# Weaving the cached sequences' attention into the loop over head pairs of the first layer

## The chip, the cores and the metric

The kernel runs on one core of a Trainium2 chip. The metric is the device time of the core in microseconds, the median of a few runs.

## The reference, cut to what matters

One inference step of a two-layer encoder for two groups of requests that share the weights: one prompt of 512 frames, and 8 sequences of 16 new frames, each with a cache of 256 earlier frames. Width 1024. Layer one is stick-breaking attention with 16 heads of 64, layer two differential attention over a shared K/V. All data is float32. The part that the change touches, in layer one:

```python
q, k, v, g = jnp.split(jnp.dot(h, p['w_in_a'][i]), 4, axis=-1)
...
k_all = jnp.concatenate([caches[0][i], k], axis=1)   # cached sequences only
...
z = jnp.einsum('bqhd,bkhd->bhqk', q, k) * (SB_HEAD_DIM ** -0.5)
mask = k_pos[None, :] < q_pos[:, None]
log_beta = jax.nn.log_sigmoid(z)
log_stay = jnp.where(mask, jax.nn.log_sigmoid(-z), 0.0)
later = lax.cumsum(log_stay, axis=3, reverse=True) - log_stay
a = jnp.where(mask, jnp.exp(log_beta + later), 0.0)
o = jnp.einsum('bhqk,bkhd->bqhd', a, v)
...
y = jnp.dot(o.reshape(b, t, SB_WIDTH) * jax.nn.silu(g), p['w_out_a'][i])
```

The kernel computes a as sigmoid(z) times the running product of sigmoid(-z) over the later keys.

## The kernel before, in words

The engines' streams are written out by hand and joined by semaphores: PE multiplies and transposes, ACT (ScalarE) does sigmoids and reads of PSUM, DVE (VectorE) scans and products, POOL small copies, SP issues the DMAs. 640 frames lie in five tiles of 128, the last one holding the 8 sequences' new frames. Large products run as three matmuls of split operands (`parts`, L1497 to L1499). PSUM has 8 banks.

Three stages of the first layer matter here.

The pair loop: 8 pairs of heads (`pair_a`). A pair has 8 units `UNITS`, two heads by four query tiles, widest first: units 0 and 1 have 512 keys, 2 and 3 have 384, 4 and 5 256, 6 and 7 128. A unit is: scores on PE (L1660) and the mask (L1663) into one of banks 0 to 3; two sigmoids on ACT (`sig`, L787 and L788) into `beta` and `stay`, a ring of four units; a backward scan (`scan`, L1233) and a product (`mul`, L1240) on DVE; one to four transposes on PE (`turn_a`, L1671) into bank 4 or 5; their read on ACT (`read_at`, L795) into `AT`. Ahead of `sig` for the unit four later, ACT waits until this unit is turned, and in its stream that `sig` stands before this unit's `read_at`. Beside every unit PE does an eighth of the gate projection of the pair (`gate`, six matmuls of 320 columns into bank 7), whose weights are split by ACT (`g_high`, L773) and DVE (`g_low`, L1224). At the end of a pair `values_a` (L1679) multiplies with v into bank 6, and DVE reads it (L1255).

The cached sequences (`sample_a`), 8 steps, after the pair loop: 16 transposes turn the cached keys (`turn_k`, L1708) into banks 0 and 1, read by ACT (L827) and DVE (L1275); POOL places the new keys and queries (`stage_new`, L622); two groups of four scores and a mask (L1719, L1722) into banks 2 and 3; sigmoids (L834, L835), scan (L1283) and product (L1288); six transposes into banks 4 and 5 (L1743), read by ACT (L846, L847); 24 value products (L1757) into bank 6; a read (L854), two transposes into bank 7 (L1730) and DVE's picking out of the own head (`take_o`, L1296). SP loads per sequence 1 MB of keys and 1 MB of values and, from the output in HBM, the new values.

The way out: ACT splits the first output weights (`w_high`, L687), applies `silu` to the gate (L838, with a table load); DVE multiplies (L1320); ACT and DVE split the result (`h_high` L692, `h_low` L1080); PE projects with `w_out_a` (L1497).

`HEAD` is an offset that semaphores get at the start so that waits in loops stay positive. `arena` is the one buffer in which most tiles lie.

## Time and profile before

| | us |
|---|---|
| median of 3 runs | 984.73 (984.24 to 985.5) |
| profiled execution, own time | 985.42 |
| its span, first to last instruction | 983.6 |
| PE busy | 897.2 (91%) |
| DVE busy | 471.0 (48%) |
| ACT busy | 412.3 (42%) |
| PE's share of the chain that ended last | 81% |
| mean granted TensorE clock, share of full speed | 0.962 |

All times in rows count from the start of the span. The ends of matmuls are modelled: a block of four transposes is listed with 0.6 us though the next instruction can start 0.11 us after each, so what a block costs PE is read from start to start, not from its listed length. A row of several merged instructions has "x4" or so behind it; a float32 product is two records.

### The profile page before, as it was taken

Reading aid. Unit: us, or ns where it says so; the run is one execution under the profiler, and the core shown is the slowest. Engines: PE = TensorE matmul, PEld = TensorE weight load, DVE = VectorE, ACT = ScalarE, POOL = GpSimd, SP = SyncE. Lnnn points to the kernel's source line nnn. Section 1 sums busy time; section 2 is a strip of 40 time slices with the busy share of each in tenths; the row PEclk is TensorE's granted clock in tenths of the full one; section 3 lists DMA queues with packets and bytes.
Section 4 is the critical chain, followed back from the end, with each engine's and each line's share of the span. In section 5 each row is a group of like instructions: output and inputs, shape, how many; then the busy total and the mean of one; then the engine's idle time right before and its main releaser. Section 6 shows DMA issues by size and latency. Waiting matters only on the chain.

```text
span 983.6 us, 15384 instructions
## 1 busy us (share of the span) xinstructions
PE 897.2 (91%) x5704; PEld 679.7 (69%) x5704; DVE 471.0 (48%) x844; ACT 412.3 (42%) x889; POOL 38.3 (4%) x73
## 2 busy tenths in 40 slices
PE   2899999989989999899895899999989999888995
PEld 1576666767757777655684788888868887765784
DVE  0543233212167777456624824243356565466824
ACT  3421112102156666355526622142246666456623
POOL 0000000000000000111002000000000000110002
PEclk8799999979989999999898899999999999999898
DMA  9945654565510111397323122524211021487422
GB/s 338 335 161 184 229 196 169 168 230 177 170 46 24 43 65 44 116 342 256 122 85 133 40 90 70 195 76 169 70 38 44 23 86 44 138 301 244 178 82 108
DMA packets 71724, 138.47 MB, mean 141 GB/s; under 512 B 4593, under 2 KB 22257, under 8 KB 71537
## 3 DMA queue, kind: packets, MB, share of 16 engines
q1 hardware_dynamic: 68976, 127.15, 38.0%
q0 software_dynamic: 2688, 10.49, 2.8%
q8 instruction: 42, 0.69, 0.3%
q14 instruction: 18, 0.14, 0.1%
HBM read 121.37 MB, written 16.25 MB: 140 GB/s over the span
## 4 chain that ended last, share of the span: by engine, by line
PE 81%; ACT 5%; DVE 5%; DMA 4%; issue 3%; SPq 1%; POOL 0%; ACTq 0%; DVEq 0%
PE bank L1497 19%; PE bank L1499 18%; PE bank L1498 18%; PE bank L1556 3%; PE bank L1538 3%; PE bank L1794 2%; PE bank L1660 2%; PE bank L1708 2%; PE bank L1679 2%; PE bank L1810 2%; PE bank L1671 2%; PE bank L1719 1%; PE bank L1511 1%; DMA subs<-in_subln_b 1%; PE bank L1757 1%
## 5 line engine op out<-in xcount | busy, mean ns | idle before, releaser
L1497 PE MATMUL bank<-w_parts,h_parts 128*128 128x512 f32 x640 | 258.3, 404 | 7.3 <-DVE h_parts L1080 3.7
L1499 PE MATMUL bank<-w_parts,h_parts 128*128 128x512 f32 x640 | 252.0, 394 | 0.0
L1498 PE MATMUL bank<-w_parts,h_parts 128*128 128x512 f32 x640 | 251.9, 394 | 0.0
L687 ACT ACTIVATE w_parts<-arena 128x1024 fp32r<-128x1024 f32 x64 | 67.4, 1054 | 214.2 <-PE bank L1499 190.9
L1497 PEld LDWEIGHTS bank<-w_parts,h_parts 128*128 128x128 f32 x640 | 121.9, 190 | 44.5 <-issue 14.1
L1074 DVE TENSOR_TENSOR w_parts<-arena,w_parts 128x1024 fp32r<-128x1024 f32 x64 | 78.3, 1223 | 130.8 <-ACT w_parts L687 130.2
L1499 PEld LDWEIGHTS bank<-w_parts,h_parts 128*128 128x128 f32 x640 | 121.6, 190 | 26.3
L1498 PEld LDWEIGHTS bank<-w_parts,h_parts 128*128 128x128 f32 x640 | 122.1, 191 | 23.7
L1497 PE MATMUL bank<-h_parts,w_parts 128*128 128x320 f32 x256 | 90.0, 351 | 1.5 <-ACT arena L777 0.8
L1499 PE MATMUL bank<-h_parts,w_parts 128*128 128x320 f32 x256 | 79.5, 311 | 0.0
L1498 PE MATMUL bank<-h_parts,w_parts 128*128 128x320 f32 x256 | 79.3, 310 | 0.0
L1556 PE MATMUL bank<-const,arena 128*128 128x128 f32 x280 | 46.0, 310 | 20.6 <-DVE arena L1030 12.5
L1233 DVE TENSOR_TENSOR_SCAN arena<-arena 128x511 f32<-128x511 f32 (+3 forms) x64 | 52.4, 818 | 24.9 <-ACT arena L788 24.9
L1556 PEld LDWEIGHTS bank<-const,arena 128*128 128x128 f32 x280 | 38.0, 161 | 32.2 <-issue 16.7
L1497 PEld LDWEIGHTS bank<-h_parts,w_parts 128*128 128x128 f32 x256 | 49.0, 191 | 3.1 <-issue 1.7
L1498 PEld LDWEIGHTS bank<-h_parts,w_parts 128*128 128x128 f32 x256 | 48.9, 191 | 0.0
L1499 PEld LDWEIGHTS bank<-h_parts,w_parts 128*128 128x128 f32 x256 | 48.3, 189 | 0.0
L1708 PE MATMUL bank<-const,arena 128*128 128x128 f32 x256 | 37.0, 283 | 11.1 <-ACT arena L827 5.3
L721 ACT ACTIVATE arena<-bank 128x512 f32<-128x512 f32 x36 | 21.5, 597 | 60.9 <-PE bank L1499 60.7
L787 ACT ACTIVATE arena<-bank 128x512 f32<-128x512 f32 (+3 forms) x64 | 28.4, 443 | 40.3 <-PE bank L1671 40.0
L1708 PEld LDWEIGHTS bank<-const,arena 128*128 128x128 f32 x256 | 27.1, 141 | 20.6 <-ACT arena L827 9.1
L1080 DVE TENSOR_TENSOR h_parts<-arena,h_parts 128x640 fp32r<-128x640 f32 (+1 forms) x40 | 31.2, 794 | 21.2 <-ACT h_parts L692 20.7
(157 smaller groups left out, 1161.8 us busy)
## 6 DMA issues: line engine op xcount, KB each, us to landing
arena<-in_w_in_a SPq DMA_DIRECT2D x32, 512.0 KB, 5.7
arena<-in_mod_w_b SPq DMA_DIRECT2D x24, 512.0 KB, 4.6
arena<-in_mod_w_a SPq DMA_DIRECT2D x4, 2048.0 KB, 15.2
arena<-in_mod_w_kv SPq DMA_DIRECT2D x16, 512.0 KB, 5.2
arena<-in_cache_a_k SPq DMA_DIRECT2D x8, 1024.0 KB, 6.4
arena<-in_cache_a_v SPq DMA_DIRECT2D x8, 1024.0 KB, 5.5
arena<-in_w_kv_b SPq DMA_DIRECT2D x16, 512.0 KB, 3.7
arena<-in_w_in_b SPq DMA_DIRECT2D x16, 512.0 KB, 3.9
```

Of the source, the lines that this page charges most:

```text
L687: nc.scalar.activation(whl[:, n % 2, 0, :], wraw[n % 2], ACT.Copy).then_inc(s_whi, 1)
L721: nc.scalar.activation(dst_of[kind][:, t, NC * (c % 2):NC * (c % 2 + 1)], ps[t][:, :], ACT.Copy).then_inc(s_pjA, 1)
L787: nc.scalar.activation(beta[:, u % 4, 0:w], ps[u % 4][:, 0:w], ACT.Sigmoid, scale=SCALE)
L1074: nc.vector.tensor_tensor(whl[:, n % 2, 1, :], wraw[n % 2], whl[:, n % 2, 0, :].bitcast(F32), ALU.subtract)\
L1080: nc.vector.tensor_tensor(hlo[:, k, n], h_src[name][:, k, n], hhi[:, k, n].bitcast(F32), ALU.subtract)\
L1233: nc.vector.tensor_tensor_scan(ex[:, u % 2, 0:w - 1][:, ::-1], st, st, 1.0, ALU.mult, ALU.bypass)\
L1497: mm(out, ah, wh, start=start, stop=False)
L1498: mm(out, ah, wl, start=False, stop=False)
L1499: return mm(out, al, wh, start=False, stop=stop)
L1538: last = mm(ps[5][32 * j:32 * j + 32, :], cT[:, 2 * s + kk, :], mraw[b][:, kk, :], start=s == 0, stop=s == SL - 1, skip_group_check=True)
L1556: last = tp(ps[uses[n][1]][:, P * b:P * (b + 1)], src[:, t, P * f:P * (f + 1)], ident)
L1708: last = tp(ps[c % 2][:, PAST * a + P * k:PAST * a + P * (k + 1)], kcs[b][:, k, P * (2 * c + a):P * (2 * c + a + 1)], ident)
```

## The change

The stage over the cached sequences is gone. Its work is cut in 16 halves (a sequence and 8 of its 16 heads), and half n is done inside the pair loop, whose 64 units are now steps G = 0 to 63 (8 more steps finish). Within the four steps from G = 4n: in phase 0 the keys are turned in two blocks (K0 read by ACT, K1 by DVE); in phase 1 the scores Z; in phase 2 sigmoids and scan; and for the half before, in phase 1 the turn S of its weights, in phase 2 its values W, in phase 3 the turn O of its output. All turned blocks, T of the prompt and K0, K1, S, O, take banks 4 and 5 by turns in the order of one list, and a block waits until the block two places before it is read. V (the values of a pair), Z and W share bank 6. V of pair p is now done in step 0 of pair p+1, behind two scores. The gate's six matmuls of a step are cut in two threes, between which K1, S or O stand.

Further: the scan writes over its input, so `ex` and `sex` are gone, and the product reads it one column on; `AT` is packed in 13 blocks; the cache tiles hold 512 columns instead of 1024 and lie in other places; all loops of this stage are written out; `silu` and the table load stand behind the last O; the reload of x is issued behind the last O; the first gate weights are loaded before the caches, three pairs ahead. Nothing is changed outside this stage but names and where `read_k` is defined.

```diff
-        AT = cut(KN, 0, h=2, j=NT, q=NC)
-        beta, stay, ex = cut(X, 0, b=4, n=NC), cut(X, 8, b=4, n=NC), cut(X, 16, b=2, n=NC)
+        AT = cut(KN, 0, h=2, b=13, n=P)
+        beta, stay = cut(X, 0, b=4, n=NC), cut(X, 8, b=4, n=NC)
         pr, wT = cut(KN, 0, b=2, c=2, n=NC), cut(KN, 8, b=2, n=NC)
 
...
+        UNS = 2 * NSEQ
+        turned, mids = [], []
+        for G in range(8 * PAIRS + 8):
+            n, ph = divmod(G, 4)
+            if G < 8 * PAIRS:
+                turned.append(("T", G, "act"))
+            if ph == 0 and n < UNS:
+                turned += [("K0", n, "act"), ("K1", n, "dve")]
+            if ph == 1 and 0 < n <= UNS:
+                turned.append(("S", n - 1, "act"))
+            if ph == 3 and 0 < n <= UNS:
+                turned.append(("O", n - 1, "dve"))
+            if G % 8 == 0 and 0 < G <= 8 * PAIRS:
+                mids.append(("V", G // 8 - 1, "dve"))
+            if ph == 1 and n < UNS:
+                mids.append(("Z", n, "act"))
+            if ph == 2 and 0 < n <= UNS:
+                mids.append(("W", n - 1, "act"))
...
+        def wait_turned_read(eng, k):
+            e = turned[k][2]
+            eng.wait_ge({"act": a_tA, "dve": a_tV}[e], sum(t[2] == e for t in turned[:k + 1]))
...
+        def turned_bank(kind, arg):
+            return ps[4 + turned_at[kind, arg] % 2]
...
+            sp.wait_ge(s_mdone, len(tasks))
+            load_k(0)
+            load_k(1)
+            load_v(0)
+            load_v(1)
+            sp.wait_ge(s_stored["av"], 32)
+            load_vnew(0)
+            sp.wait_ge(s_glo[0], HEAD + 1)
+            gate_weights(0, 2)
+            for p in range(PAIRS):
+                for n in (2 * p, 2 * p + 1):
+                    if n + 2 < UNS:
+                        load_k(n + 2)
+                    if n % 2 == 0 and p + 3 < PAIRS:
+                        sp.wait_ge(s_glo[0], HEAD + p + 2)
+                        gate_weights(0, p + 3)
+                    if n >= 1:
+                        load_vnew(n)
+                    if n >= 1 and n + 1 < UNS:
+                        load_v(n + 1)
...
+            for n in range(UNS):
...
+                if n:
+                    pool.wait_ge(a_o, mids_count("Z", n - 1))
...
+                for c, (dst, src) in enumerate(copies):
+                    nc.gpsimd.tensor_copy(dst, src).then_inc(c_q, 1)
+                    pool.wait_ge(c_q, 3 * n + c + 1)
...
+            def read_k0(n):
+                act.wait_ge(a_t, turned_count("K0", n))
+                if n:
+                    act.wait_ge(a_o, mids_count("Z", n - 1))
+                nc.scalar.activation(ktc[:, 0:2, 0:PAST], turned_bank("K0", n)[:, :].rearrange("p (a n) -> p a n", a=2),
+                                     ACT.Copy).then_inc(a_tA, 1)
+            def sig_s(n):
+                act.wait_ge(a_o, mids_count("Z", n))
+                if n:
+                    act.wait_ge(a_t, turned_count("S", n - 1))
+                nc.scalar.activation(sbeta, ps[6][:, 0:KEYS], ACT.Sigmoid, scale=SCALE)
+                nc.scalar.activation(sstay, ps[6][:, 0:KEYS], ACT.Sigmoid, scale=-SCALE).then_inc(a_oA, 1)
+            def read_sat(n):
+                bank = turned_bank("S", n)
+                act.wait_ge(a_t, turned_count("S", n))
+                if n:
+                    act.wait_ge(a_o, mids_count("W", n - 1))
...
+            def read_so(n):
+                act.wait_ge(a_o, mids_count("W", n))
+                if n:
+                    act.wait_ge(a_t, turned_count("O", n - 1))
+                nc.scalar.activation(so, ps[6][:, 0:P], ACT.Copy).then_inc(a_oA, 1)
...
+            for G in range(8 * PAIRS + 8):
+                p, u = divmod(G, 8)
+                n, ph = divmod(G, 4)
+                if ph == 2 and n < UNS:
+                    sig_s(n)
+                if ph == 3 and 0 < n <= UNS:
+                    read_so(n - 1)
+                if G + 4 < 8 * PAIRS:
+                    sig((G + 4) // 8, (G + 4) % 8)
+                if p < PAIRS:
+                    read_at(p, u)
+                if ph == 0 and n < UNS:
+                    read_k0(n)
+                if ph == 1 and 0 < n <= UNS:
+                    read_sat(n - 1)
+                if u == 0 and p + 1 < PAIRS:
+                    g_high(0, p + 1, (p + 1) % 2)
+                if u in (3, 7) and p < PAIRS:
+                    read_g(0, p, u // 4)
...
+            act.wait_ge(a_t, len(turned))
+            silu(0)
+            silu(1)
...
-                nc.vector.tensor_tensor_scan(ex[:, u % 2, 0:w - 1][:, ::-1], st, st, 1.0, ALU.mult, ALU.bypass)\
-                    .then_inc(a_ex, 1)
+                nc.vector.tensor_tensor_scan(st, st, st, 1.0, ALU.mult, ALU.bypass).then_inc(a_ex, 1)
...
+            def read_k1(n):
+                dve.wait_ge(a_t, turned_count("K1", n))
+                if n:
+                    dve.wait_ge(a_o, mids_count("Z", n - 1))
+                nc.vector.tensor_copy(ktc[:, 2:4, 0:PAST], turned_bank("K1", n)[:, :].rearrange("p (a n) -> p a n", a=2))\
+                    .then_inc(a_tV, 1)
+            def scan_s(n):
+                dve.wait_ge(a_oA, sum(t[2] == "act" for t in mids[:mids_count("Z", n)]))
+                st = sstay[:, KEYS - 1:0:-1]
+                nc.vector.tensor_tensor_scan(st, st, st, 1.0, ALU.mult, ALU.bypass).then_inc(c_ex, 1)
+                dve.wait_ge(c_ex, n + 1)
+                nc.vector.tensor_tensor(sbeta[:, 0:KEYS - 1], sbeta[:, 0:KEYS - 1], sstay[:, 1:KEYS], ALU.mult)\
+                    .then_inc(c_mul, 1)
+            def take_o(n):
...
+            for G in range(8 * PAIRS + 8):
+                p, u = divmod(G, 8)
+                n, ph = divmod(G, 4)
+                if ph == 1 and n < UNS:
+                    read_k1(n)
+                if G + 4 < 8 * PAIRS:
+                    scan((G + 4) // 8, (G + 4) % 8)
+                    mul((G + 4) // 8, (G + 4) % 8)
+                if u == 0 and 0 < p <= PAIRS:
+                    read_v(p - 1)
+                if u == 1 and p + 1 < PAIRS:
+                    g_low(0, p + 1, (p + 1) % 2)
+                if ph == 2 and n < UNS:
+                    scan_s(n)
+                if ph == 3 and 0 < n <= UNS:
+                    take_o(n - 1)
...
+            def turn_bank(kind, arg):
+                k = turned_at[kind, arg]
+                if k >= 2:
+                    wait_turned_read(pe, k - 2)
+                return turned_bank(kind, arg)
...
+            def turn_k_a(n, half):
+                bank = turn_bank(f"K{half}", n)
+                pe.wait_ge(c_k[n % 2], 16 * (n // 2 + 1))
+                for a in range(2):
+                    for k in range(PK):
+                        last = tp(bank[:, PAST * a + P * k:PAST * a + P * (k + 1)],
+                                  kc[n % 2][:, k, P * (2 * half + a):P * (2 * half + a + 1)], ident)
+                last.then_inc(a_t, 1)
+            def scores_new(n):
+                bank = mid_bank("Z", n)
+                wait_turned_read(pe, turned_at["K0", n])
+                wait_turned_read(pe, turned_at["K1", n])
+                pe.wait_ge(c_q, 3 * n + 3)
...
+                mm(bank[:, PAST:KEYS], identb, mask_new, start=False, stop=True, skip_group_check=True).then_inc(a_o, 1)
+            def turn_new(n):
+                bank = turn_bank("S", n)
+                pe.wait_ge(c_mul, n + 1)
...
+                last.then_inc(a_t, 1)
+            def values_new(n):
...
+            def turn_new_o(n):
+                bank = turn_bank("O", n)
+                wait_mids_read(pe, mids_at["W", n])
+                tp(bank[:, 0:P], so, ident).then_inc(a_t, 1)
+            scores_a(0)
+            scores_a(2)
             for idx in range(len(HALVES[1])):
                 turn("q2a", idx)
             wait_stage_read(pe, "q2a")
-            for p in range(PAIRS):
-                pair_a(p, p % 2, p + 1 < PAIRS)
+            pe.wait_ge(s_zero, 1)
+            for G in range(8 * PAIRS + 8):
+                p, u = divmod(G, 8)
+                n, ph = divmod(G, 4)
+                if u % 2 == 0 and G + 4 < 8 * PAIRS:
+                    scores_a(G + 4)
+                if u == 0 and 0 < p <= PAIRS:
+                    values_a(p - 1)
+                if p < PAIRS:
+                    turn_a(G)
+                if ph == 0 and n < UNS:
+                    turn_k_a(n, 0)
+                if p < PAIRS:
+                    gate(0, p, p % 2, u, (0,))
+                if ph == 0 and n < UNS:
+                    turn_k_a(n, 1)
+                if ph == 1 and 0 < n <= UNS:
+                    turn_new(n - 1)
+                if ph == 3 and 0 < n <= UNS:
+                    turn_new_o(n - 1)
+                if p < PAIRS:
+                    gate(0, p, p % 2, u, (1,))
+                if ph == 1 and n < UNS:
+                    scores_new(n)
+                if ph == 2 and 0 < n <= UNS:
+                    values_new(n - 1)
```

## Rows read from the trace of the kernel before

**Rows 1.** Busy us (instructions) of PE, PEld, DVE, ACT, POOL; PEclk, DMA share, GB/s.

```profile
285.30:409.70 124.40, 121.43 (x852) 91.96 (x853) 88.93 (x139) 77.65 (x207) 0.02 (x1) 1.00 0.12 39
...
409.70:470.00 60.30, 51.91 (x720) 32.54 (x720) 33.69 (x64) 34.46 (x92) 10.99 (x25) 1.00 0.88 310
...
474.00:476.00 2.00, 2.00 (x6) 1.51 (x6) 2.00 (x3) 1.49 (x3) 0.00 (x0) 0.50 0.11 19
```

**Rows 2.** Timeline (start us, us, engine, line, operation), the first turned block of the pair loop.

```profile
286.04 0.61 PE L1671 MATMUL bank<-const,arena 128*128 128x128 f32 x4
```

**Rows 3.** Chain that ended last in order of time (start us, us, what), first output projection.

```profile
473.15 0.76 PE bank L1497
```

**Rows 4.** Timeline of pair 3, first half, with the values of pair 2 ahead of it.

```profile
330.05 2.38 PE L1679 MATMUL bank<-arena 128*64 128x512 f32 x16 [0.26 <-ACT arena L795]
...
332.36 0.70 PE L1660 MATMUL bank<-arena 64*128 64x256 f32 x4
...
333.11 0.61 PE L1671 MATMUL bank<-const,arena 128*128 128x128 f32 x4
...
334.10 0.38 ACT L788 ACTIVATE arena<-bank 128x256 f32<-128x256 f32 x1
...
334.36 0.61 ACT L795 ACTIVATE arena<-bank 128x512 f32<-128x512 f32 x1
...
334.43 0.60 PE L1671 MATMUL bank<-const,arena 128*128 128x128 f32 x4
...
335.84 0.49 PE L1660 MATMUL bank<-arena 64*128 64x128 f32 x4
```

**Rows 5.** Timeline of pair 3, second half.

```profile
338.91 1.13 PE L1660 MATMUL bank<-arena 64*128 64x512 f32 x4
...
340.10 0.39 PE L1671 MATMUL bank<-const,arena 128*128 128x128 f32 x2
...
340.52 0.60 ACT L787 ACTIVATE arena<-bank 128x512 f32<-128x512 f32 x1 [0.96 <-PE bank L1671]
...
341.01 0.59 ACT L788 ACTIVATE arena<-bank 128x512 f32<-128x512 f32 x1
...
341.49 0.39 ACT L795 ACTIVATE arena<-bank 128x256 f32<-128x256 f32 x1
...
341.73 1.22 DVE L1233 TENSOR_TENSOR_SCAN arena<-arena 128x511 f32<-128x511 f32 x1 [1.64 <-ACT arena L788]
...
342.98 0.69 DVE L1240 TENSOR_TENSOR arena<-arena 128x511 f32<-128x511 f32 x1
```

**Rows 6.** Timeline of one step over the cached sequences: scores, then values.

```profile
427.24 0.67 PE L1719 MATMUL bank<-arena 128*32 128x272 f32 x8
...
427.95 1.92 PE L1757 MATMUL bank<-arena 128*32 128x128 f32 x48
```

**Rows 7.** Groups of instructions by line and shape, pair loop and cached sequences.

```profile
L1275 DVE COPY arena<-bank 128x512 f32<-128x512 f32 x16 | 11.1, 691 | 11.0 <-PE bank L1708 11.0
```

**Rows 8.** Timeline of the end of the sequences' stage.

```profile
464.44 1.05 ACT L687 ACTIVATE w_parts<-arena 128x1024 fp32r<-128x1024 f32 x1
...
466.36 1.28 ACT L838 ACT_TABLE_LOAD   x1
...
467.66 1.36 ACT L838 ACTIVATE arena<-arena 128x640 f32<-128x640 f32 x2
...
468.93 0.36 ACT L854 ACTIVATE arena<-bank 128x256 f32<-128x256 f32 x1
...
470.44 0.83 DVE L1320 TENSOR_TENSOR arena<-arena 128x640 f32<-128x640 f32 x1
...
471.30 0.74 ACT L692 ACTIVATE h_parts<-arena 128x640 fp32r<-128x640 f32 x1 [2.01 <-DVE arena L1320]
```

**Rows 9.** One line's instructions: count, ns min/median/max, first and last start, form.

```profile
L1283 DVE TENSOR_TENSOR_SCAN arena<-arena x16: 722/730/842, 414.6 to 463.0; 128x271 f32<-128x271 f32 x16
```

**Rows 10.** DMA issues of the page: out<-in, engine, count, KB each, median us to landing.

```profile
arena<-in_w_in_a SPq DMA_DIRECT2D x32, 512.0 KB, 5.7
```

More of the change, by code:

```diff
@@ new lines, in take_o @@
+            def take_o(n):
+                bank, s_, four = turned_bank("O", n), n // 2, slice(4 * (n % 2), 4 * (n % 2) + 4)
+                dve.wait_ge(a_t, turned_count("O", n))
+                for h in range(2):
+                    rows = slice(HD * h, HD * (h + 1))
+                    own = bank[rows, 0:P].rearrange("p (a n) -> p a n", a=4)[:, :, NEW * h:NEW * (h + 1)]
+                    ins = nc.vector.tensor_copy(qT[rows, four, SEQ + NEW * s_:SEQ + NEW * (s_ + 1)], own)
+                ins.then_inc(a_tV, 1)
@@ L1315, in _ @@
             w_low(SL * YA)
-            take_o(NSEQ - 1)
-            dve.wait_ge(c_od, HEAD + NSEQ)
+            dve.wait_ge(a_tV, sum(t[2] == "dve" for t in turned))
+            dve.wait_ge(a_oV, PAIRS)
             for k in range(KT):
@@ L1677, in values_a @@
                 for j in range(NT):
                     for h in range(2):
-                        last = mm(ps[6][HD * h:HD * (h + 1), P * j:SEQ], v[:, j, P * p + HD * h:P * p + HD * (h + 1)],
-                                  AT[:, h, j, P * j:SEQ], start=j == 0, stop=True, skip_group_check=True)
-                last.then_inc(a_av, 1)
-            def pair_a(p, b, more):
-                for u in range(8):
-                    if u % 2 == 0 and u < 4:
-                        scores_a(p, 2 + u // 2)
-                    elif u % 2 == 0 and more:
-                        scores_a(p + 1, u // 2 - 2)
-                    turn_a(p, u)
-                    gate(0, p, b, u)
-                values_a(p)
@@ new lines, in scores_new @@
+            def scores_new(n):
[3 more added lines that the diff above has]
+                pe.wait_ge(c_q, 3 * n + 3)
+                for j in range(4):
+                    mm(bank[32 * j:32 * j + 32, 0:KEYS], qb[:, j, :], ktc[:, j, :], start=True, stop=True,
+                       skip_group_check=True)
+                mm(bank[:, PAST:KEYS], identb, mask_new, start=False, stop=True, skip_group_check=True).then_inc(a_o, 1)
```

396 lines of the change are left out of this document (137 added, 259 removed).

## The prediction, made before the changed kernel was run

> **What bounds the kernel now.** I read first the busy time by stretches, because a mean over the kernel hides the stage that changes. In the pair loop PE is busy 121.4 of 124.4 us, DVE 88.9 and ACT 77.7; over the cached sequences PE is still busy 51.9 of 60.3 us, with the DMA engines at 0.88 of their time and 310 GB/s [rows 1]. So the second stage looks bound by memory and handovers, but only some 8 us of it are free of PE. Then the timeline of one pair: what PE does from start to start, and when ACT and DVE hand back what PE's next block waits for [rows 4, 5]. The stage to be compared starts with the first turned block at 286.04 and ends with the first output projection at 473.15: 187.1 us [rows 2, 3]. A pair lasts (333.11 - 286.04) / 3 = 15.69 us [rows 2, 4]. The span is 983.6 us, the execution's own time 985.42, the median of the runs 984.73.
>
> **PE's work, moved but not removed.** A transpose costs 0.11 us (0.61 for four against 0.39 for two [rows 4, 5]). From one block of four to the next it is 1.32 us [rows 4], so the gate's six matmuls cost 0.88, a half of them 0.44. A score block behind a gate starts 0.09 late: 334.43 + 1.32 = 335.75, it starts at 335.84 [rows 4]. One half sequence then costs PE: K0 and K1 8 x 0.11 = 0.88; S 0.33; O 0.11; Z 0.71 (427.24 to 427.95) + 0.09 = 0.80; W 1.92 / 2 + 0.09 = 1.05 [rows 6]. Sum 3.17 us, 6.34 a pair. Bounds: 2.9 without the late starts and with Z at its listed 0.67, 3.5 if every switch from gate to transposes and back costs 0.1 where the gate is cut in two. I take 3.17, since in 1.32 us transposes and gate leave no such gap. Of the pair of before, the wait for the last read ahead of V goes: it is 0.26 by its row [rows 4], 0.4 counted from where the gate's last matmul could have been followed. V now stands behind the next pair's scores (0.75 us, 332.36 to 333.11), which cover the read. PE's work is 15.69 - 0.41 + 6.34 = 21.6 us a pair, 173.0 for eight. DVE gets per pair two copies of K1 (0.69 each [rows 7]), two scans and products (0.73 [rows 9] and about 0.46), and four small copies, some 5 us on top of 11.1 (88.9 / 8 [rows 1]); ACT about 4.6 on 9.7. Neither fills 21.6 us, so neither bounds by its sum. Order does.
>
> **The waits that the new order makes.** K1 is two places behind T(G) in the list, so it takes T(G)'s bank and waits for `read_at(G)`. ACT does that only behind `sig(G+4)`, which itself starts when T(G) is turned. In the trace, from T's start to the end of that read: 334.36 + 0.61 - 333.11 = 1.86 us in the first half of a pair and 341.49 + 0.39 - 340.10 = 1.78 in the second [rows 4, 5]; with 0.05 to hand over, K1 can start at 1.91 and 1.83. PE is there after T, K0 and half a gate: 0.44 + 0.44 + 0.44 = 1.32, and 0.22 + 0.88 = 1.10. Waits: 0.59 and 0.73 us. Behind K1 stand the half gate, the next T, and all else of PE; nothing can pass.
>
> S is two places behind K1 and waits for DVE's copy of K1, which stands in DVE's stream at phase 1, behind `scan` and `mul` of G+4. Second half: those start when the sigmoids are through, and the product ends at 342.98 + 0.69 - 340.10 = 3.57 us after T's start [rows 5]; the copy (0.69) ends at 4.26. PE reaches S at 1.83 + K1 0.44 + gate 0.44 + T 0.22 + gate 0.44 = 3.37. Wait 0.94. First half: sigmoids through at 334.10 + 0.38 - 333.11 = 1.37 [rows 4], scan and product of 255 columns about 1.2 (rows 5 have 1.91 for 511), V's read 0.69, K1's copy 0.69: 4.0; PE is there at 1.91 + 4 x 0.44 = 3.67. Wait 0.33. So 2.6 us a pair, 20.7 for eight. Bounds: 0 if ACT and DVE turn out ahead of PE everywhere, and 3.6 a pair if the in-place scan (a scan that writes what it reads is not in the trace; the product does so already at 0.69) or further blocks add 1 us. Where I looked for further waits there is room: the weights for T come four steps ahead; W needs the sigmoids of Z, over 1.4 us after Z, with two scores, T and a gate between; O needs a read of 0.36 us [rows 8] behind T and a half gate; K0 needs DVE's picking of O, which in the second half ends only 0.1 us or so before V and T let PE come to K0. That last is the thinnest.
>
> **Both ends of the loop.** Pair 0 has no S, W, O in its first half (-1.5, and the wait -0.3); the last pair has no scores of a next one: 0.75, 1.19 [rows 4, 5] and one between them, with three late starts -3.2, and its last K1 and S don't wait (-1.7). After V(7) the last half comes bare: S 0.33, 0.9 to read it, W 1.0, its read 0.3 with handovers: 2.6 us to the end of that read. Then ACT does the split of weights (1.05), the table load (1.28) and `silu` (0.68), DVE the product (0.83), ACT 0.74, DVE 0.83, with 0.5 of handovers: 5.9 [rows 8]. Before, table load and two `silu` lay beside the last values and it was 473.15 - (468.93 + 0.36) = 3.9 [rows 3, 8]. DVE's `w_low` fits beside the table load.
>
> **The DMAs.** SP no longer waits for the end of the loop to load caches. A half is 0.5 MB of keys and 0.5 MB of values in some 12 us, 90 GB/s where 310 were reached [rows 1]; a load of 0.5 MB with the same 2 KB rows lands in 5.7 us [rows 10], and SP issues each six or more steps ahead of its use. In SP's stream the gate weights wait for `g_low` one step later than the key load ahead of them, so no queue is held. The first keys are issued once the modulation is done, before 276, and used after 286. Cost 0, and 0 to 2 us for the reload of x, now issued behind the loop and ahead of the third piece of output weights; two pieces are in place by then and cover it. Packing `AT` and writing the loops out: 0, bounds -2 and +1.
>
> **A port.** A scan of 271 columns took 722 to 842 ns beside POOL's copies [rows 9]; 48 copies now run beside the prompt's scans. The Trainium skill ("SBUF — State Buffer", on the shared port pair) says that a DVE operation with two SBUF inputs and a GpSimd operation that reads SBUF exclude each other for a whole instruction. The row agrees in kind: 0.12 us at most. POOL starts right behind Z, where DVE's next waited-for result is two steps away, so I price it at 0. If all 48 copies lay on the path it would be 48 x 0.12 = 5.8 us.
>
> **The sum.** 173.0 + 20.7 - 2.0 (waits absent at the ends) - 4.7 (work absent) + 2.6 + 5.9 = 195.5 us against 187.1: +8.4. Own time 985.42 + 8.4 = 993.8; the profiled execution lay 0.7 over the median, so 993.1. TensorE stays at its upper level in the loop (1.00 now in both stretches, with gaps of the same size) and restarts at 0.50 after the tail, as before [rows 1]; that costs both alike.
>
> **The rivals.**
> - The woven work meets no wait: PE's queue simply fills. Then the 18.7 us of waits are gone: 985.4 + 8.4 - 18.7 = 975.1, by the median 974. For it: PE waits only 3 us in 124 in the loop of before [rows 1]. Against: there the bank's former block was two units back with a gate between. It turns faster when the waits are under 10.3 us in all, 1.3 a pair.
> - Only K1 waits, and DVE's copy comes in time: S's 8.9 us (10.2 less 1.3 at the ends) go, 984.
> - The waits are there and more join (K0 behind the picking of O, W behind the sigmoids, scan in place slower, POOL): 1 us a pair more, 1001. It takes over if DVE falls behind by more than the 0.1 us of slack before K0.
> - The change does not do what it says, and the caches come late: the first steps wait for keys. 0.5 MB at a time leaves no room for it; I give it nothing of its own.
>
> **How the numbers follow.** Forecast, waits of 1.6 to 3.2 us a pair: 993, chance 0.58, own range 988 to 998. No waits or few: 0.24. K1 only: 0.11. More waits: 0.07. Within 0.2% is 2 us either way, what a measurement here can tell. Faster 0.25, same 0.10, slower 0.65. Range 976 to 1001.
>
> **What would show it.** In the changed trace: a pair lasts 24.2 us; PE waits before K1 for ACT's read of T about 0.6 and 0.7 us, and before S for DVE's copy of K1 about 0.3 and 0.9, once per four steps each; no DMA releases anything in the loop; V is not waited for; first output matmul some 195 us after the first T, with 5.9 us between the last read and it. I am wrong if the pair lasts 22 us, or if the gate's cut adds work, or if K0 or W waits.

## The result: 5.6 us slower, and the profile after

The changed kernel takes 989.78 us (median of 18 runs, 987.42 to 997.89) against 984.21 (18 runs, 982.06 to 988.07) beside it on the same chip: 1.0072, 95% interval 1.0055 to 1.0089. The forecast was 993.0 in a range of 976 to 1001, on the side of slower.

| | before | after |
|---|---|---|
| median, us | 984.21 | 989.78 |
| profiled execution, its span | 985.42, 983.6 | 987.42, 985.6 |
| first T | 286.04 | 279.68 |
| first output matmul | 473.15 | 477.13 |
| the stage between them | 187.1 | 197.5 |
| from there to the end of the span | 510.5 | 508.5 |
| PE busy | 897.2 | 895.2 |

The profiled pair differs by 2.0 us only, and the table says where: -6.4 ahead of the stage, +10.3 in it, -2.0 behind it. The first of these is not in the code that was changed; the section on the 6 us ahead of the loop comes to it. Whether the last belongs to the change is not shown: from the first output matmul to the end the traces of the woven loop take 508.0 to 511.0 us, those of the loop of before 510.1 to 510.8. The stretches of after are, from the start of a pair to the next, the whole stage, and a stretch far ahead of it (columns as in [rows 1]):

```profile
302.23:326.62 24.39, 22.63 (x200) 15.54 (x200) 16.40 (x28) 14.30 (x39) 2.10 (x6) 1.00 0.35 112
279.65:477.13 197.48, 177.99 (x1569) 123.24 (x1569) 127.94 (x221) 115.65 (x310) 16.77 (x47) 0.99 0.32 104
200.00:206.00 6.00, 6.00 (x32) 4.11 (x33) 0.95 (x4) 1.06 (x1) 0.00 (x0) 1.00 1.03 415
```

A pair lasts 24.39 us where 15.69 was, with the two halves of a sequence in it; PE is listed as busy for 22.63 of it and idle for 1.76. The clock is granted in full. Before, PE was busy 97.6% of the loop [rows 1]; now 92.8%. The timeline of one pair after, its first half (T, K0, K1, T of the next step, S, Z; ACT's and DVE's rows are those that the starts hang on; the gate's matmuls and other rows between these are left out; an idle time and its releaser stand in square brackets):

```profile
350.95 0.66 PE L1721 MATMUL bank<-const,arena 128*128 128x128 f32 x4
351.44 0.60 PE L1739 MATMUL bank<-const,arena 128*128 128x128 f32 x4
...
352.24 0.60 ACT L848 ACTIVATE arena<-bank 128x512 f32<-128x512 f32 x1
352.90 0.66 PE L1739 MATMUL bank<-const,arena 128*128 128x128 f32 x4 [0.42 <-ACT arena L848]
353.84 0.60 PE L1721 MATMUL bank<-const,arena 128*128 128x128 f32 x4
354.18 0.68 DVE L1296 COPY arena<-bank 128x512 f32<-128x512 f32 x1
354.92 0.55 PE L1758 MATMUL bank<-const,arena 128*128 128x128 f32 x3
355.83 0.67 PE L1749 MATMUL bank<-arena 128*32 128x272 f32 x8
```

and its second half:

```profile
361.98 0.39 PE L1721 MATMUL bank<-const,arena 128*128 128x128 f32 x2
362.21 0.60 PE L1739 MATMUL bank<-const,arena 128*128 128x128 f32 x4
363.44 0.39 ACT L848 ACTIVATE arena<-bank 128x256 f32<-128x256 f32 x1
363.58 1.22 DVE L1284 TENSOR_TENSOR_SCAN arena<-arena 128x511 f32<-128x511 f32 x1 [2.03 <-ACT arena L841]
363.88 0.66 PE L1739 MATMUL bank<-const,arena 128*128 128x128 f32 x4 [0.64 <-ACT arena L848]
...
365.57 0.69 DVE L1296 COPY arena<-bank 128x512 f32<-128x512 f32 x1
366.31 0.55 PE L1758 MATMUL bank<-const,arena 128*128 128x128 f32 x3 [0.67 <-DVE arena L1296]
```

Read it by starts: K1 starts 1.95 and 1.90 us after T, right behind the end of ACT's read of T (352.24 + 0.60 = 352.84; 363.44 + 0.39 = 363.83). S starts 3.97 and 4.33 us after T, right behind DVE's copy of K1, which stands behind that scan and product. No other wait of PE in the loop recurs in every half; no DMA releases one.

How long the waits are has to be read from the starts too. A gate matmul is listed with 0.31 us though the next one starts 0.15 later, so the idle time behind it is listed 0.16 short: K1's 0.42 counts from 352.48, while T, K0 and half a gate at their costs (0.44 us each) would have let it start at 351.44 + 0.88 = 352.32. From there K1 waits 0.58 us, and 363.88 - 363.09 = 0.79 in the second half. S could have started at 353.84 + 0.88 = 354.72 and at 364.82 + 0.66 = 365.48: it waits 0.20, which no row lists, and 0.83. That is 2.40 us a pair, against 1.73 in square brackets, and leaves 21.99 of work. (The prediction counts V's wait the same way, 0.4 where the row has 0.26.) The listed waits of PE in the loop (us in total, times, longest):

```profile
PE bank L1739 <- ACT arena L848: 7.8, 15, 0.6
...
PE bank L1758 <- DVE arena L1296: 4.6, 7, 0.7
```

K1's wait is listed in 15 halves, that of S in 7, those with the wide scan ahead of the copy. The end of the stage (last read of values, first output matmul):

```profile
471.02 0.28 ACT L877 ACTIVATE arena<-bank 128x128 f32<-128x128 f32 x1 [1.16 <-PE bank L1770]
...
477.13 0.77 PE L1533 MATMUL bank<-w_parts,h_parts 128*128 128x512 f32 x1 [5.39 <-DVE h_parts L1132]
```

From the end of that read to the matmul: 5.83 us, against 3.9 before [rows 3, 8].

### The profile page after: what moved, and what is told of

Read it like the earlier page. It is cut to its first block, busy times and chain, and to the rows that moved or that the text cites. A ratio compares the mean times of both kernels' runs of the same rounds, so it can differ in the third digit from the quotient of the medians.

```text
span 985.6 us, 15073 instructions
## 1 busy us (share of the span) xinstructions
PE 895.2 (91%) x5704; PEld 673.6 (68%) x5704; DVE 474.5 (48%) x860; ACT 414.1 (42%) x897; POOL 44.8 (5%) x97
## 4 chain that ended last, share of the span: by engine, by line
PE 82%; DVE 6%; ACT 5%; issue 4%; DMA 2%; SPq 1%; POOL 0%; ACTq 0%; DVEq 0%
PE bank L1533 19%; PE bank L1534 18%; PE bank L1535 18%; PE bank L1592 3%; PE bank L1574 3%; PE bank L1697 2%; PE bank L1854 2%; PE bank L1721 2%; PE bank L1730 2%; PE bank L1870 2%; PE bank L1770 2%; DMA subs<-in_subln_b 1%; PE bank L1547 1%; DVE arena L1284 1%; PE bank L1749 1%
## 5 line engine op out<-in xcount | busy, mean ns | idle before, releaser
L1533 PE MATMUL bank<-h_parts,w_parts 128*128 128x320 f32 x256 | 93.4, 365 | 1.2 <-ACT arena L829 0.5
L1535 PE MATMUL bank<-h_parts,w_parts 128*128 128x320 f32 x256 | 79.2, 309 | 0.0
L1534 PE MATMUL bank<-h_parts,w_parts 128*128 128x320 f32 x256 | 79.1, 309 | 0.0
L1592 PE MATMUL bank<-const,arena 128*128 128x128 f32 x280 | 44.6, 302 | 23.1 <-DVE arena L1082 12.7
L1592 PEld LDWEIGHTS bank<-const,arena 128*128 128x128 f32 x280 | 36.1, 155 | 34.8 <-issue 16.8
L744 ACT ACTIVATE h_parts<-arena 128x640 fp32r<-128x640 f32 (+1 forms) x40 | 27.8, 712 | 25.4 <-PE bank L1535 14.2
L1168 DVE COPY arena<-bank 128x512 f32<-128x512 f32 x24 | 16.4, 690 | 40.8 <-PE bank L1535 40.8
```

The lines of the kernel that those rows point to most:

```text
L744: nc.scalar.activation(hhi[:, k, n], h_src[name][:, k, n], ACT.Copy).then_inc(s_hhi, 1)
L1533: mm(out, ah, wh, start=start, stop=False)
L1534: mm(out, ah, wl, start=False, stop=False)
L1535: return mm(out, al, wh, start=False, stop=stop)
L1592: last = tp(ps[uses[n][1]][:, P * b:P * (b + 1)], src[:, t, P * f:P * (f + 1)], ident)
```

## Are the waits what it costs? Three kernels that move one read or two

The theory: K1 waits since ACT does the sigmoids of the step four later ahead of its read of T, and S waits since DVE does that step's scan and product ahead of its copy of K1. Each order can be turned by itself, with no wait taken away. The first edit, on ACT:

```diff
+                if p < PAIRS and ph == 0:
+                    read_at(p, u)
                 if G + 4 < 8 * PAIRS:
                     sig((G + 4) // 8, (G + 4) % 8)
-                if p < PAIRS:
+                if p < PAIRS and ph:
                     read_at(p, u)
```

> Changed kernel with one edit: in phase 0 ACT reads T(G) before the two sigmoids of G+4, not after. Theory (K1 waits for that read, and S waits for DVE's copy of K1 behind the scan and product): K1's wait of 0.6 and 0.7 us goes, but the sigmoids, and with them scan, product and K1 copy, end 0.4 to 0.6 us later, and S now waits 1.5 and 2.0 us. The last wait in the chain is S's, so the pair gets longer, not shorter: 24.4 to about 25.3 us, the kernel 7 us slower than the changed one, about 996. Rival 1 (only the wait for K1 matters): a pair shrinks by 1.3 us, the kernel by 10 us to about 979. Rival 2 (work, not waits, makes the pair long): no change from 989.

Measured: 991.63 us (6 runs), 1.0077 of before (1.0058 to 1.0096); the pair lasts 25.04. K1 waits no more, S waits more, and the pair gets longer as expected (to 25.3), since the sigmoids now come later and with them scan, product and copy. K1, then S, in the halves of one pair:

```profile
303.13 0.63 PE L1741 MATMUL bank<-const,arena 128*128 128x128 f32 x4
...
306.16 0.55 PE L1760 MATMUL bank<-const,arena 128*128 128x128 f32 x3 [0.92 <-DVE arena L1298]
...
314.33 0.60 PE L1741 MATMUL bank<-const,arena 128*128 128x128 f32 x4
...
317.77 0.55 PE L1760 MATMUL bank<-const,arena 128*128 128x128 f32 x3 [1.34 <-DVE arena L1298]
```

From start to start, against after, K1 comes 0.58 + 0.79 = 1.37 earlier behind the block ahead of it and S 0.94 + 0.72 = 1.66 later; T of the next step, which takes the bank of K0, comes 0.07 + 0.29 later, behind ACT's read of K0. That makes the 0.65 by which the pair grew.

The second edit, on DVE alone:

```diff
-                if ph == 1 and n < UNS:
+                if ph == 0 and n < UNS:
                     read_k1(n)
                 if G + 4 < 8 * PAIRS:
                     scan((G + 4) // 8, (G + 4) % 8)
```

> Changed kernel with one edit: DVE copies K1 in phase 0 ahead of the scan and product of G+4, not in phase 1 behind them. Theory: S's wait (0.3 and 0.9 us a pair) goes, K1's stays: a pair 24.4 to 23.1 us, the kernel 9 us faster than the changed one, about 980, i.e. 4 us faster than before. Rival 1 (only K1's wait matters): no change, 989. Rival 2 (DVE is short of time, another wait comes in its place, at K0 for the picking of O or at T): under 3 us gained.

Measured: 984.79 us (12 runs, 982.39 to 992.5), 1.0017 (0.9996 to 1.0039), no difference from before by the median; the pair lasts 23.66, 0.73 less than in after. S waits no more, K1 still does. K1, then S:

```profile
301.63 0.66 PE L1739 MATMUL bank<-const,arena 128*128 128x128 f32 x4 [0.42 <-ACT arena L848]
...
303.45 0.49 PE L1758 MATMUL bank<-const,arena 128*128 128x128 f32 x3
304.73 0.67 PE L1749 MATMUL bank<-arena 128*32 128x272 f32 x8 [0.36 <-DVE arena L1319]
...
312.77 0.66 PE L1739 MATMUL bank<-const,arena 128*128 128x128 f32 x4 [0.63 <-ACT arena L848]
...
314.37 0.49 PE L1758 MATMUL bank<-const,arena 128*128 128x128 f32 x3
```

It is less than the 1.3 expected: the gaps before S shrink by 0.20 + 0.82 = 1.02 us, and in the first half Z now comes 0.37 later, behind DVE's read of V. The median hides two groups of times, seven from 982.4 to 985.5 and five from 988.8 to 992.5. The trace is one of the lower, and its stage, 192.4 us, is still 5.3 longer than that of before; the section on the 6 us ahead of the loop tells what makes the groups.

Both edits together:

> Changed kernel with both edits of the two runs before. Theory: no block of PE waits in the loop; a pair is its work, 21.8 us (21.6 to 22.0); the kernel 19 us faster than the changed one, about 970, i.e. 14 us faster than before. Rival (the cut gate and the switches between kinds of blocks add work): a pair stays at 23 us or more without any wait in the rows, 979 or more.

Measured: 972.62 us (5 runs), 0.9882 (0.9867 to 0.9897): 11.6 us faster than before and some 17 faster than the change as made. The pair lasts 22.60. The same starts (T, K0, K1, T, S, Z), with ACT's read of K0, and of the second half K1, T and S:

```profile
322.41 0.66 PE L1723 MATMUL bank<-const,arena 128*128 128x128 f32 x4
322.90 0.60 PE L1741 MATMUL bank<-const,arena 128*128 128x128 f32 x4
323.78 0.63 PE L1741 MATMUL bank<-const,arena 128*128 128x128 f32 x4
324.12 0.62 ACT L855 ACTIVATE arena<-bank 128x512 f32<-128x512 f32 x1
324.79 0.66 PE L1723 MATMUL bank<-const,arena 128*128 128x128 f32 x4
325.73 0.49 PE L1760 MATMUL bank<-const,arena 128*128 128x128 f32 x3
326.84 0.67 PE L1751 MATMUL bank<-arena 128*32 128x272 f32 x8 [0.18 <-DVE arena L1321]
...
334.10 0.60 PE L1741 MATMUL bank<-const,arena 128*128 128x128 f32 x4
...
335.32 0.44 PE L1723 MATMUL bank<-const,arena 128*128 128x128 f32 x2 [0.18 <-ACT arena L855]
...
336.04 0.49 PE L1760 MATMUL bank<-const,arena 128*128 128x128 f32 x3
```

K1 stands 1.37 us after T instead of 1.95 and S 3.32 instead of 3.97. The pair gains 24.39 - 22.60 = 1.79 us. From start to start the gaps before K1 shrink by 0.58 + 0.79 and those before S by 0.14 + 0.77, 2.28 in all; 0.49 comes back, since T of the next step now waits for ACT's read of K0 (324.12 + 0.62 = 324.74, then T) and comes 0.07 + 0.28 later, and Z 0.20 later in the first half and 0.06 earlier in the second. So the waits before K1 and S are real and cost their length, less what the next bank takes back. The pair is 0.8 longer than the 21.8 expected, because the expectation left out those two waits: at T and Z they come to 0.13 + 0.34 + 0.25 = 0.7 us against the costs of the blocks ahead, and without them it would last 21.9. The rival that PE simply fills is refuted for the order of the change and nearly true for this one.

In the stage the two edits give 197.45 - 184.62 = 12.8 us. Against before (187.1) the stage is 2.5 us shorter, not 11.6: the first T stands at 278.97 here and at 286.04 in the trace of before. Those 7 us are the matter of the section on the 6 us.

## Does the cut of the gate add work or hide a wait?

The changed kernel, with the six gate matmuls in one piece:

```diff
-                    gate(0, p, p % 2, u, (0,))
+                    gate(0, p, p % 2, u)
...
-                if p < PAIRS:
-                    gate(0, p, p % 2, u, (1,))
```

> The changed kernel with the six gate matmuls of a step in one piece ahead of K1, S and O, as before the change. My theory (K1 and S wait for ACT and DVE; the half gate that now stands behind them would fill that wait): K1 and S start at the same time after T, PE has 0.44 us less to do behind each, so up to 0.9 us a half, bounded by waits of 0.6 to 0.7 each: pair 24.4 to some 23.3, kernel 7 to 9 us faster than the changed one, 981 to 983 where that is 989.8. Rival 1 (the cut itself adds work, since every switch from gate to turns and back costs something): the same direction, but the waits before K1 and S stay at 0.6 and the work shrinks. Rival 2 (the waits are modelled shadows, PE is bound by its work): no change, 989.

Measured: 987.06 us (12 runs, 979.7 to 989.37), 1.0009 (0.9985 to 1.0033); the pair lasts 23.48, 0.91 less than after. The first half of a pair (T, K0, K1, T):

```profile
331.08 0.66 PE L1721 MATMUL bank<-const,arena 128*128 128x128 f32 x4
331.58 0.60 PE L1739 MATMUL bank<-const,arena 128*128 128x128 f32 x4
333.04 0.65 PE L1739 MATMUL bank<-const,arena 128*128 128x128 f32 x4
333.53 0.66 PE L1721 MATMUL bank<-const,arena 128*128 128x128 f32 x4
```

K1 starts 1.96 us after T as it did in after (1.95), with no wait listed: the other half of the gate now fills it, and T of the next step starts 0.49 behind K1 instead of 0.94. In the second half K1 keeps a wait of 0.20 and S one of 0.62. S starts 3.97 and 4.33 us after T, to the hundredth as in after. The saving is that of a filled wait, 0.9 expected: the half of the gate that stood behind S now lies ahead of a start that doesn't move. It is no evidence of a price of the cut itself. That price has to be read where PE waits in neither order, around O: from T to the next scores after takes 1.48 and 1.26 us in the two halves, with the gate whole it is 1.46 and 1.25. So the cut adds 0.02 us there at most. What the new blocks add is a late start behind gate matmuls, cut or whole: in after T of the next step starts 0.06 late (352.90 + 0.88 = 353.78 against 353.84) and Z 0.05 beyond the 0.09 that the sum has for it (354.92 + 0.33 + 0.44 + 0.09 = 355.78 against 355.83). The median of this kernel is some 5 us above what the pair promises (989.8 less eight times 0.91), for a reason outside the stage (the section after the next).

## The side edits cost nothing

The kernel before, with the scan over its input, the product reading one column on, and the pair loop written out on ACT and DVE:

```diff
-                nc.vector.tensor_tensor_scan(ex[:, u % 2, 0:w - 1][:, ::-1], st, st, 1.0, ALU.mult, ALU.bypass)\
-                    .then_inc(a_ex, 1)
+                nc.vector.tensor_tensor_scan(st, st, st, 1.0, ALU.mult, ALU.bypass).then_inc(a_ex, 1)
...
-            with act.Fori(0, PAIRS // 2 - 1) as it:
-                for b in range(2):
-                    pair_a(it * 2 + b, b, True)
+            for p in range(PAIRS - 2):
+                pair_a(p, p % 2, True)
```

> The kernel before with two side edits of the change alone: the scan writes over its input and the product reads it one column on, and the pair loop is written out on ACT and DVE. My theory (both cost nothing): the pair stays 15.69 us, the scan of 511 columns 1.22 us, 984.2. The rival (the scan in place is slower, or written out code costs instruction loading): the scan longer than 1.22 or pairs over 15.8, up to 992. Besides: if the trace has its first T at 286 the written out code does not move the part ahead of the loop; at 279 it does.

Measured: 984.56 us (12 runs), 1.0005 (0.9989 to 1.0021). The scan of 511 columns in groups by shape (busy us, mean ns), in place:

```profile
L1232 DVE TENSOR_TENSOR_SCAN arena<-arena 128x511 f32<-128x511 f32 x16 | 19.5, 1218 | 12.3 <-ACT arena L788 12.3
```

It takes 1218 ns against 1.22 us [rows 5]. The bound of 1 us a pair for it was far too wide. The pair loop is written out on ACT and DVE alone here.

## The 6 us ahead of the loop

In the first profiled pair of executions PE runs through 200 to 206 us in after and stands for half of them in before. The same stretch of before:

```profile
200.00:206.00 6.00, 3.06 (x10) 1.40 (x10) 0.00 (x0) 0.00 (x0) 0.00 (x0) 0.68 0.82 314
```

Three us are idle, and the clock falls to 0.68 of full speed in the mean of the stretch. PE waits 2.96 us for a modulation weight (`in_mod_w_b`), and ACT waits 13.9 us for one of `in_w_in_a`. The DMAs issued from 180 to 215 us in before, of the page's kind of [rows 10]:

```profile
arena<-in_mod_w_b SPq DMA_DIRECT2D x4, 512.0 KB, 5.3
out_av_p<-arena POOLq DMA_DIRECT2D x1, 2048.0 KB, 11.4
...
out_av_s<-arena POOLq DMA_DIRECT2D x1, 512.0 KB, 13.3
```

POOL's queue carries the store of the new values beside them, 2.5 MB in two pieces of 11 and 13 us. A second look at the kernel before:

> The kernel before, unchanged, for a second trace. In the trace of before the first turned block of the pair loop starts at 286.0 us, in that of the changed kernel at 279.7, though nothing ahead of it is changed, and the granted clock between 200 and 220 us is 0.74 in the one and 1.00 in the other. Theory: that is a stall of weight loads beside the stores of the new values, which comes in some executions of either kernel; this trace starts the loop anywhere between 279.5 and 286.5, and the stage from there to the first output projection takes 187.1 us within 0.3. Rival: the preamble of before always takes 286 us, and the change shortens it; then 286.0 again.

Measured: 986.4 us, first T at 286.45, PE busy 2.26 of those 6 us. The stall was there again, and the stage lasted 187.3. So it is not chance in before. Next, the kernel before with that store behind the read of a later chunk:

```diff
+            wait_chunk_read(pool, 5)
             store("av", v, 3)
```

> The kernel before, but POOL stores the new values to HBM only after the fifth chunk is read, later than the weight loads of 192 to 206 us, where PE stands for 3 us and the clock falls. My theory (the store beside the loads of the projection weights costs the 7 us by which the first T comes later in the kernel before, 286.0 against 279.7): first T at 279 to 280, the stage unchanged at 187.1, 977.5, ratio 0.993. The rival (the stall comes from something else, such as the order in which queues share the DMA engines in one execution): first T stays at 286, ratio 1.000.

Measured: 978.47 us (6 runs, 977.31 to 979.64), 0.9948 (0.9930 to 0.9967). First T at 279.49, first output matmul at 466.75: the stage is 187.3, unchanged. The stretch has no stall:

```profile
200.00:206.00 6.00, 6.00 (x35) 4.17 (x34) 1.71 (x4) 1.06 (x1) 0.00 (x0) 1.00 0.64 215
```

The stall needs the store beside the weight loads: one wait more for POOL gives 6.1 us back. It needs something more too, for the trace of after has the same store at the same place and no stall. What tells the traces apart is SP's issue of the two modulation loads right ahead of the store, in before and in after:

```profile
192.03 1.78 SPq L476 DMA_DIRECT2D arena<-in_mod_w_b  x2
...
193.02 0.88 SPq L513 DMA_DIRECT2D arena<-in_mod_w_b  x2
```

POOL issues its store 0.14 and 0.15 us behind the start of these rows. In the six traces with the stall SP takes 1.40 to 2.29 us for the pair of loads, in the four that have the early store and no stall 0.88; with the later store 1.89 to 2.37 does no harm. So it looks as if the second load, when it is issued late, stands behind the store. No run forced that order, and what the store takes from the load (engines, memory or the order of packets) is not told apart.

After's 18 times lie in two groups, 10 from 987.4 to 989.9 and 8 from 993.1 to 997.9. The changed kernel twice more, as it is:

> The changed kernel itself once more, beside the same with the later store. My theory: again two groups, 987 to 990 and 993 to 998, 6 to 7 us apart, whose lower one agrees with the kernel with the later store; if the profiled execution falls in the upper group, its trace has the stall at 200 to 206 us and its first T at 286 instead of 279.7, with the pair still at 24.39. The rival (a state of the loop): in the upper group the pair is longer.

and with the same later store:

> The changed kernel, with POOL's store of the new values later, as in the run before it on the old kernel. My theory (the changed kernel's two groups of times, 987 to 990 and 993 to 998, are executions without and with the stall of some 6 us beside that store at 200 to 206 us): the upper group is gone, all executions 987 to 990, median 988.5, and against the old kernel with the same store edit (978.5) the price of the weave is 10 us instead of the 5.6 seen. The rival (the two groups come from elsewhere, such as the loop): both groups are still there, up to 998.

As it is: 990.4 us (8 runs, 988.12 to 995.56), five at up to 991.2 and three from 993.0 on. This time the profiled execution is one of the upper group (993.03), and the stretch of it is that of before:

```profile
200.00:206.00 6.00, 3.21 (x12) 1.42 (x10) 0.00 (x0) 0.87 (x1) 0.00 (x0) 0.71 0.80 313
```

First T at 284.09, while V starts at 304.25 and 328.64, so the pair is still 24.39. The groups come from ahead of the stage, not from the loop. With the later store: 986.92 us (12 runs, 986.12 to 988.38), 1.0027 (1.0014 to 1.0040), no upper group. Its first T stands at 277.31 and its stage is 197.45.

Two other kernels on the woven loop show the same in their traces: the one with the gate whole (PE busy 3.01 of the 6 us, first T at 285.96; 7 of its 12 times from 987.0 to 989.4, 5 from 979.7 to 983.6), and the one with the first move of `silu` below (2.64, 285.31).

So the change also met the stall less often: before has it in both of its traces, after in one of two. This is what brought the median 5.6 us instead of more. With the store moved in both, from their ratios to the kernel before, the weave costs 1.0027 / 0.9948 = 1.0079, 7.8 us; by the two medians 986.92 - 978.47 = 8.4 us. By the traces it is 10.2 in the stage, less 2.2 by which its first T stood earlier; without a stall the first T stands anywhere from 277.3 to 279.7, and that is not explained. Why SP's issue takes longer in some executions, and why the woven program escapes the stall in a good half of its own, stays open. The work ahead of the loop is the same, and the loops written out on ACT and DVE alone do not do it (the kernel of the side edits takes 982.9 to 988.0 and has PE busy 4.05 of those 6 us).

The same holds for the two edits together. With the later store they take 973.21 us against 978.47 for the kernel before with that store, 5.3 us less (its run is in the next section), and the stage takes 184.63 against 187.26, 2.6 less. That is what the weave with both reads moved is worth without the stall; the larger part of the 11.6 us is the stall, which before has in both its traces, while the kernel with both edits has none in its trace and times (972.1 to 974.5) that lie together.

## Two tries at the tail, both missed

The table load and `silu` went behind the last O, 2 us of tail. On top of both edits they were moved ahead of the last read of values:

```diff
+                    if n == UNS:
+                        act.wait_ge(s_gr[0], HEAD + 2 * PAIRS)
+                        w_high(SL * YA)
+                        silu(0)
+                        silu(1)
```

> Both reads first, as in e3, and in the last half the split of the output weights, the table load and silu of the gate stand ahead of ACT's read of the last turned weights' successor, that is beside PE's last turns and values instead of behind the last O. My theory (the tail of 5.9 us between the last read and the first output matmul was 3.9 in the kernel before because table load and silu lay beside work): tail about 3.9 us, the pair unchanged at 22.6, so 2 us less than e3: 970 to 971, ratio to before 0.986. Rival (the table load delays the read of the last values, W, by as much as the tail loses): no change against e3, 972.6.

Measured: 977.64 us (12 runs, 975.24 to 984.78), 0.9945 (0.9924 to 0.9966): 5 slower than without, and some 4 when the executions above 980 are left out. The rival named the mechanism, a read of the last values that comes late, but expected a draw. ACT's read of the last values comes late, and O behind it; the first output matmul follows 9.87 us after the start of V(7)'s copy instead of 8.27. This 1.6 is all that the stage gains in length (186.22 against 184.62); the rest of the difference lies outside it and is not explained:

```profile
463.75 1.28 ACT L880 ACT_TABLE_LOAD   x1
...
466.31 0.26 ACT L877 ACTIVATE arena<-bank 128x128 f32<-128x128 f32 x1
466.71 0.45 PE L1779 MATMUL bank<-const,arena 128*128 128x128 f32 x1 [2.96 <-ACT arena L877]
```

A second place, in ACT's idle time beside the values of the prompt, was tried with the later store, and beside it the same kernel without the move:

> Both reads first (e3) and the later store. My theory (e3's executions had no stall, 972.1 to 974.5): the same times, median 972.5, and none above 976. Rival (the later store is itself late for the values of the sequences, which SP loads from that output): first T later than 279.5 or a DMA wait in the first steps, 974 or more.

> The former, and the split of the output weights, the table load and the first silu stand right behind the last read of the gate, where ACT is idle for 2.3 us beside the last values of the prompt; the second silu stands behind the last read. They take 1.05 + 1.28 + 0.68 = 3.0 us, so the read of the last turned weights comes 1.0 to 1.4 us later than without, and the table load and one silu (2.0) and the split (1.05) leave the tail behind the last O. My theory: from the start of V(7)'s copy to the first output matmul 8.3 us become 6.7 or so, kernel 1.6 us faster than the former, 971. Rival (as with the earlier move, whatever delays the last reads costs more than it gives back): 972.5 or more.

Measured: without the move 973.21 us (5 runs, 971.29 to 974.36), 0.9876 (0.9853 to 0.9898), as fast as with the store where it was. With it 976.49 us (6 runs), 0.9920 (0.9900 to 0.9939), 3.3 slower, of which the stage has 3.0. The timeline of the latter:

```profile
451.37 0.88 SPq L493 DMA_DIRECT2D arena<-in_w_out_a  x2
...
455.44 1.06 ACT L740 ACTIVATE w_parts<-arena 128x1024 fp32r<-128x1024 f32 x1 [2.83 <-DMA arena<-in_w_out_a]
...
459.06 1.37 PE L1773 MATMUL bank<-arena 128*32 128x128 f32 x24 [4.14 <-issue]
```

The gap of ACT was there, but the weights were not: SP issues them at 451.37, behind the load of the last new values, and they land 4 us later. The split waits 2.83 us for them, all else of ACT stands behind it, and PE is idle for 4.14. The gap in the timeline showed a free engine and said nothing of what the moved instruction needs. That DMA's place in SP's stream would have to move first; this wasn't tried.

## Why the prediction was right, point by point

- **The starts of K1 and S.** Predicted 1.91 and 1.83 after T, and 4.0 and 4.31; measured 1.95 and 1.90, 3.97 and 4.33. The order in the streams and the durations of [rows 4, 5] were enough, and the two reads that were named are the two that hold.
- **The waits, 2.6 us a pair.** Predicted 0.59 and 0.73 before K1, 0.33 and 0.94 before S; from start to start they measure 0.58, 0.79, 0.20 and 0.83, 2.40 in all. The mechanism and three of the four sizes held. For the first S no wait is listed, but it starts at 354.92, right behind the end of the copy (354.18 + 0.68 = 354.86) and 0.20 behind where PE's work ahead of it would have let it.
- **PE's work, 21.6 us a pair, was 0.4 short.** It measures 24.39 - 2.40 = 21.99. The sum had a late start behind the gate for Z and W, and none for the other new blocks: T of the next step behind K1 and half a gate starts 0.06 late in both halves, O costs 0.06 more in each, Z 0.05, K0 0.05 once, and V, which now follows scores instead of the gate, comes 0.10 later behind them. In the pair the short work and the long waits partly cancel, 24.2 against 24.39. That the cut of the gate adds work was named as a way to be wrong: around O it adds 0.02 at most.
- **K0, W and O** don't wait inside the loop in the order of the change, as predicted (K0 has 0.3 us once); the slack of 0.1 before K0 held. The last W and O, behind the loop, wait 0.7 and 0.5, which the prediction has among the ends.
- **The ends.** V(7) done to the read done 2.55 (2.6), the tail 5.83 (5.9). First T to first output matmul 197.5 (195.5): eight pairs times 0.2 make 1.5 of the missing 2.
- **The caches, the port, the scan in place, the loops written out** cost nothing. Loads of 0.5 MB landed in 3.5 and 3.7 us. The new scans of 271 columns took 715 ns in the mean (722 to 842 before [rows 9]) and their product 441, but in the new order they don't stand beside POOL's copies (in the pair above the copies end at 358.20 and 369.04, the scans start at 358.83 and 371.66). The longest copy, 1109 ns where the median is 234, lies beside DVE's split of gate weights at 285.00, and that split took 1256 ns where their median is 1224. The Trainium skill ("SBUF — State Buffer", the shared port pair) has the one who comes second wait; those two lengths agree that here it is POOL, which nobody waits for. No run tested the port by itself.
- **What the sum left out.** It took the 280 us ahead of the stage and the 510 behind as fixed. The first differs between executions by 6 us, by the stall of the previous section, and the change shifts how often. In the step "own time 985.42 + 8.4" the stage was 2 us short (10.3 in the first trace, 10.2 with the store moved). That the kernel with the store moved ends near 8.4 all the same (7.8 by the ratios) is luck, since 2 us ahead of the stage went the other way. The median missed the forecast by 3.2 us because of the stall: 8 of 18 executions lie at the forecast or above, 993 to 998, and 10 below.

## What to carry to other kernels

When work of another loop is woven in through shared banks, list for each block which engine frees its bank and what stands ahead of that read in the engine's stream: two lines moved (a read ahead of the sigmoids, a copy ahead of the scan) took 12.8 us out of the stage, from 10.3 us longer than before to 2.5 shorter. Here only both together paid in full: the read of T alone made the pair 0.65 us longer, the copy of K1 alone 0.73 shorter, both 1.79. Add up the waits from start to start, since an idle time is listed short where ends are modelled, and a wait listed nowhere may still be one. Before an instruction goes into another engine's idle gap, look up when its operands land, and before two single traces are subtracted, look at the stretch ahead of the change: here it differed by more than the result.

## What the runs showed of the hardware that was not expected

- A store of 2.5 MB by POOL's queue beside weight loads: in the six traces with the stall PE is idle for 2.0 to 3.7 of 6 us, with a granted clock of 0.68 to 0.92 of full speed in the stretch; 6.1 us for the kernel before. On the loop of before it comes in every trace, on the woven one in some.
- After 4.14 us of idle time the next 24 products took 1.37 us instead of 1.00 (the kernel with the silu in the gap against the one without it), with a granted clock of 0.63 in the mean of 459.0 to 460.6 and 1.00 from 455.0 to 459.0: here a wait cost more than its length, as the clock fell behind it.
- A scan in place costs the same as one into another tile, 1218 against 1219 ns for 511 columns.
